# Decoder layer with expert retrieval: a third query buffer, kept score blocks, and the last blocks summed by tile

## The edit

Groups 1 and 2 have three buffers for the query weights, and the third is loaded when the mixing matmuls are done. The steps of the norm of all tiles in groups 1 and 2 (before: of the last tile of each) stand close together in VectorE's order, with no slots between. 36 blocks, not 32, are scored ahead of the sums; they are scored in the order 4 to 35, 0 to 3, so the four that are summed first are scored last, stay in their buffers and are neither stored nor loaded; scoring ahead ends at a later tick. For the first two tiles ScalarE scales all 8 one-hot tokens of a unit, where VectorE did 4 of them. The last four blocks are summed tile by tile and half by half, not block by block, and the joins of a tile wait for its own half. Some loads (the second gate buffer, the saved tokens) are issued later.

```diff
-PARTED = 32
-SHARED = NOH // 2
+PARTED = 36
+SHARED = (0, 0, NOH // 2)
+NLAST = 4
...
     if b < PARTED:
-        return TURN_AT[0] + 8 + (TURN_AT[2] - TURN_AT[0]) * (b - FIRST_PARTED) / (PARTED - FIRST_PARTED)
+        return TURN_AT[0] + 8 + (TURN_AT[2] + 44 - TURN_AT[0]) * (b - FIRST_PARTED) / (PARTED - FIRST_PARTED)
     if b < PARTED + LEAD:
-        return TURN_AT[2] + 14 + 9 * (b - PARTED)
+        return TURN_AT[2] + 56 + 4 * (b - PARTED)
...
+def scored_block(k):
+    if k < PARTED - NKEPT:
+        return k + NKEPT
+    return k - (PARTED - NKEPT) if k < PARTED else k
...
-    gaps = (1, 1.5, 2, 2.2, 2.4, 2.6, 4.5) if g and n == GTS[g] - 1 else (1, 2, 3, 4, 5, 6, 9)
+    gaps = (1, 1.5, 2, 2.2, 2.4, 2.6, 4.5) if g else (1, 2, 3, 4, 5, 6, 9)
...
+            elif hp >= 3:
+                sp.wait_ge(q_unit, HP * g + hp - 2)
+            r = hp % len(wq[g])
+            sp.dma_start(wq[g][r][:], a["wq"][hp]).then_inc(wq_in[r], 16)
...
                 sp.wait_ge(mixed, 2 * KTS[g])
+                load_query(g, 2)
                 load_keys(g)
...
-                sp.dma_start(ub[b % NUB][:], a["uT"][b]).then_inc(u_in[b % NUB], 16)
+                sp.dma_start(ub[b % NUB][:], a["uT"][scored_block(b)]).then_inc(u_in[b % NUB], 16)
...
-                if b < PARTED:
-                    if b >= NKEPT:
-                        sp.wait_ge(v_done, b - NKEPT + 1)
-                    else:
-                        sp.wait_ge(e_out[b], 16 * len(range(b, PARTED, NKEPT)))
+                if NKEPT <= b < PARTED:
+                    if b < 2 * NKEPT:
+                        sp.wait_ge(e_out[b % NKEPT], 16 * (PARTED // NKEPT - 1))
                     sp.dma_start(gel_kept[b % NKEPT][:], e_scr[b]).then_inc(v_in[b % NVB], 16)
...
-            for b in range(PARTED):
+            for b in range(PARTED - NKEPT):
...
-                    yield T_D - 9
+                    yield T_D - (9, 6)[q]
...
-            yield T_D - 7
+            yield sum_at(NK // 2)
             sp.wait_ge(share_step, 2 * DT)
...
-                for j in range(SHARED, NOH):
+                for j in range(SHARED[u // per], NOH):
...
-                yield T_END + i
+                yield T_END - 18 + i
...
-                dve.wait_ge(tile_done, i + 1)
                 for half in range(2):
                     cols = slice(half * HALF, (half + 1) * HALF)
+                    dve.wait_ge(tile_done, 2 * i + half + 1)
...
+            for i in range(DT):
+                for half in range(2):
+                    for b in range(NK - NLAST, NK):
+                        yield sum_at(NK - NLAST) + 6 * (2 * i + half) + b - NK + NLAST
...
+                        ins = nc.tensor.matmul(sum_bank(i, half)[:], dense_tile(b)[:, i * P:(i + 1) * P],
+                                               vb[b % NVB][:, half * HALF:(half + 1) * HALF], start=False, stop=b == NK - 1)
+                    ins.then_inc(tile_done, 1)
```

More of the change, by code:

```diff
@@ L133, in dense_at, with score_place @@
     if b < PARTED:
-        return TURN_AT[0] + 8 + (TURN_AT[2] - TURN_AT[0]) * (b - FIRST_PARTED) / (PARTED - FIRST_PARTED)
+        return TURN_AT[0] + 8 + (TURN_AT[2] + 44 - TURN_AT[0]) * (b - FIRST_PARTED) / (PARTED - FIRST_PARTED)
     if b < PARTED + LEAD:
-        return TURN_AT[2] + 14 + 9 * (b - PARTED)
+        return TURN_AT[2] + 56 + 4 * (b - PARTED)
     return sum_at(b - LEAD) + 5
+def scored_block(k):
+    if k < PARTED - NKEPT:
+        return k + NKEPT
+    return k - (PARTED - NKEPT) if k < PARTED else k
+def score_place(b):
+    if b < NKEPT:
+        return b + PARTED - NKEPT
+    return b - NKEPT if b < PARTED else b
 def hot_at(u):
@@ L342, in build @@
           for g in range(NG)]
-    wq = [[at(f"wq{g}{r}", ((82, 86), (48, 76), (8, 42))[g][r], [P, D]) for r in range(2)] for g in range(NG)]
+    wq = [[at(f"wq{g}{r}", kib, [P, D]) for r, kib in enumerate(((82, 86), (48, 76, 58.5), (8, 42, 38))[g])]
+          for g in range(NG)]
     wq_early = [at(f"wq_early{r}", 65 + 4 * r, [P, D]) for r in range(2)]
@@ L473, in down_count @@
     def down_count(b):
-        parted = len(range(b % NVB, min(b + 1, PARTED), NVB))
+        parted = len(range(b % NVB + NVB, min(b + 1, PARTED), NVB))
         return 16 * (b // NVB + 1 + parted)
@@ L507, in build @@
     k_in, wq_in, q_unit, q_copied, scored, s_copied, s_stored = (
-        sem("k_in"), [sem("wq_in0"), sem("wq_in1")], sem("q_unit"), sem("q_copied"), sem("scored"), sem("s_copied"),
+        sem("k_in"), [sem("wq_in0"), sem("wq_in1"), sem("wq_in2")], sem("q_unit"), sem("q_copied"), sem("scored"), sem("s_copied"),
         [sem("s_stored0"), sem("s_stored1")])
@@ L552, in query_weights @@
     def query_weights(g, hp):
-        return wq_early[hp - 2] if g == 0 and hp in (2, 3) else wq[g][hp % 2]
+        return wq_early[hp - 2] if g == 0 and hp in (2, 3) else wq[g][hp % len(wq[g])]
     def query_count(g, hp):
-        return 16 * (hp // 2 + (0 if hp >= 4 else 1)) if g == 0 else 16 * (HP // 2 * g + hp // 2)
+        if g == 0:
+            return 16 * (hp // 2 + (0 if hp >= 4 else 1))
+        r = hp % 3
+        return 16 * ((HP // 2 - 1 if r < 2 else 0) + len(range(r, HP, 3)) * (g - 1) + hp // 3 + 1)
     @block.sync
@@ L644, in load_query @@
                 return
-            if hp >= 2:
-                sp.wait_ge(q_unit, HP * g + hp - (3 if g == 0 and hp in (4, 5) else 1))
-            sp.dma_start(wq[g][hp % 2][:], a["wq"][hp]).then_inc(wq_in[hp % 2], 16)
+            if g == 0 and hp >= 2:
+                sp.wait_ge(q_unit, hp - (3 if hp in (4, 5) else 1))
+            elif hp >= 3:
+                sp.wait_ge(q_unit, HP * g + hp - 2)
+            r = hp % len(wq[g])
+            sp.dma_start(wq[g][r][:], a["wq"][hp]).then_inc(wq_in[r], 16)
         def load_keys(g):
@@ L709, in scoring @@
                 yield query_at(g, i) + query_len(g, i)
-                if i + 2 < HP:
-                    load_query(g, i + 2)
+                if i + len(wq[g]) < HP:
+                    load_query(g, i + len(wq[g]))
         def scores_out(g):
@@ L745, in down_in @@
                 sp.dma_start(vb[b % NVB][:], a["v"][b * P:(b + 1) * P]).then_inc(v_in[b % NVB], 16)
-                if b < PARTED:
-                    if b >= NKEPT:
-                        sp.wait_ge(v_done, b - NKEPT + 1)
-                    else:
-                        sp.wait_ge(e_out[b], 16 * len(range(b, PARTED, NKEPT)))
+                if NKEPT <= b < PARTED:
+                    if b < 2 * NKEPT:
+                        sp.wait_ge(e_out[b % NKEPT], 16 * (PARTED // NKEPT - 1))
                     sp.dma_start(gel_kept[b % NKEPT][:], e_scr[b]).then_inc(v_in[b % NVB], 16)
         def parted_out():
-            for b in range(PARTED):
+            for b in range(PARTED - NKEPT):
                 yield dense_at(b) + 7
                 sp.wait_ge(gel_done, b + 1)
-                sp.dma_start(e_scr[b], gel_kept[b % NKEPT][:]).then_inc(e_out[b % NKEPT], 16)
+                sp.dma_start(e_scr[scored_block(b)], gel_kept[b % NKEPT][:]).then_inc(e_out[b % NKEPT], 16)
         def gates_out():
@@ L926, in evacuate @@
                     act.wait_ge(k_saved[j % 2], 16 * (H // 2 * g + j // 2))
+                if j == 0 and g == NG - 1:
+                    act.wait_ge(q_unit, HP * g - 1)
                 nc.scalar.activation(keys[g][j % 2][:, old], bank, ACT.Copy).then_inc(evac, 1)
@@ L1023, in flipped @@
                 t = T0S[g] + n
-                yield norm_at(g, n + 1) + (9 if g and n == GTS[g] - 1 else 14)
+                yield norm_at(g, n + 1) + (9 if g else 14)
                 for half in range(2):
@@ L1457, in dense_hots @@
                                         ALU.is_equal).then_inc(hot_ready, 1)
[L1458 to L1464, removed]
+                shared = SHARED[i]
+                ins = nc.vector.tensor_tensor(hot_c[u % 2][:], turned_d[:, 1, own].unsqueeze(2).to_broadcast([P, NOH, P]),
+                                              spread_c, ALU.is_equal)
+                if shared:
+                    dve.wait_ge(hot_ready, u + 1)
+                    rows = hot_r[u % 2][:, 0:shared]
+                    mine = slice(NOH * c, NOH * c + shared)
+                    ins = nc.vector.tensor_tensor(rows, rows, turned_d[:, 2, mine].unsqueeze(2).to_broadcast([P, shared, P]),
+                                                  ALU.mult)
+                ins.then_inc(hot_step, 1)
         def dense_gates():
             for b in range(NK):
-                yield sum_at(b) - (5 if b < PARTED else 9)
-                dve.wait_ge(gel_done, b + 1)
-                if b < PARTED:
+                last = max(b - (NK - NLAST), 0)
+                yield sum_at(b - last) + last - (5 if b < PARTED else 9)
+                dve.wait_ge(gel_done, score_place(b) + 1)
+                if NKEPT <= b < PARTED:
                     dve.wait_ge(v_in[b % NVB], down_count(b))
@@ L1789, in flips @@
                 t = T0S[g] + n
```

(18 more changed lines are left out.)

## What the kernel has to compute

```python
q = (yb @ w_q).reshape(chunk, 8, 2, 128)                 # 8 heads, two halves
s = einsum('chpk,hpnk->chpn', q, sub_keys)               # 128 keys per half
s1, i1 = top_k(s[:, :, 0], 16); s2, i2 = top_k(s[:, :, 1], 16)
cand = s1[..., :, None] + s2[..., None, :]               # 16 x 16 sums
sc, ci = top_k(cand, 16)
idx = row * 128 + col                                    # one of 16384 experts
gate = softmax(sc)
act = gelu(einsum('ched,cd->che', u[idx], yb))
y_out = einsum('ched,cd->ce...', gate * act, v[idx])     # 128 experts per token
h = layer_norm(ALPHA * h + y_out)
```

## Where the time went without the edit

| what | value |
|---|---|
| median of 3 runs | 3205.89 us (3205.48 to 3210.61) |
| the profiled execution's own time | 3202.13 us |
| its span in the profile | 3200.3 us, 31439 instructions |
| PE, DVE, ACT, POOL busy | 90%, 78%, 29%, 29% of the span |
| DMA over the span | 1047.40 MB, mean 327 GB/s |
| chain that ended last | PE 62%, DVE 20%, DMA 11%, issue 4% |
| 1440 to 1520 us | PE 57.25 of 80 us, DMA share 0.99, 397 GB/s |
| 1680 to 1760 us | DVE 76.96 of 80 us, ACT 30.93, DMA share 0.61 |
| 1920 to 2000 us | PE 43.00 of 80 us, DVE 69.49, granted clock 0.79 |
| 2080 to 2160 us | PE 69.41 of 80 us, DMA share 0.97, 374 GB/s |

### One profiled run, no edit

How to read it: one execution, slowest core, us unless ns; L and a number is a source line. 1 busy time by engine, 2 the same in 40 slices (tenths; PEclk the granted TensorE clock), 3 DMA queues, 4 the chain that set the end, 5 groups by cost and what they waited for, 6 DMA issues and landing times.

```text
span 3200.3 us, 31439 instructions
## 1 busy us (share of the span) xinstructions
PE 2881.7 (90%) x9793; PEld 1691.7 (53%) x9793; DVE 2498.4 (78%) x5196; ACT 928.6 (29%) x2555; POOL 916.4 (29%) x866
## 2 busy tenths in 40 slices
PE   9999999987798899877988885889999999999997
PEld 7785666543454555533555554334455555555553
DVE  2115678889998999899879998678777887877777
ACT  2311456611225656311133434111112111111110
POOL 1101234523333444433000012223233333333331
PEclk9999999998898999988999987899999999999999
DMA  5735889899998889899446468999999999999994
GB/s 188 250 112 195 322 302 339 321 390 386 419 402 320 327 312 332 342 403 397 170 160 215 172 235 332 397 374 386 394 406 395 397 403 409 403 400 402 388 399 196
DMA packets 225445, 1047.40 MB, mean 327 GB/s; under 512 B 23424, under 2 KB 70016, under 8 KB 141440
## 3 DMA queue, kind: packets, MB, share of 16 engines
q0 software_dynamic: 92160, 671.13, 53.6%
q1 hardware_dynamic: 132112, 374.13, 31.7%
q10 hardware_dynamic: 1008, 0.14, 0.0%
HBM read 995.50 MB, written 49.81 MB: 327 GB/s over the span
## 4 chain that ended last, share of the span: by engine, by line
PE 62%; DVE 20%; DMA 11%; issue 4%; ACT 2%; SPq 1%; POOL 0%; DVEq 0%; POOLq 0%; ACTq 0%
PE w_ps L1875 15%; PE r_o L1889 12%; PE w_ps L1643 12%; PE w_ps L1889 6%; DVE z_e L1530 5%; DVE ring L1572 4%; DMA ring<-uv,idx 4%; PE r_o L1821 4%; PE r_o L1643 4%; DMA gel_kept<-e_scr 2%; DVE hot_r L1456 2%; DMA ub<-uT 2%; PE w_ps L1689 1%; PE w_ps L1821 1%; PE r_o L1728 1%
## 5 line engine op out<-in xcount | busy, mean ns | idle before, releaser
L899 POOL DMA_INDIRECT ring<-uv,idx x640 | 758.7, 1185 | 1969.1 <-DVE z_e L1530 1902.9
L1530 DVE SCALAR_TENSOR_TENSOR z_e<-ring,coef,z_e 128x1024 f32<-128x1024 f32 x640 | 818.9, 1279 | 209.7 <-ACT coef L1131 209.3
L1572 DVE CUSTOM_DVE_ANT_0 ring<-ring,ytok 128x1024 f32<-128x1024 f32 x640 | 778.3, 1216 | 21.6 <-DMA ring<-uv,idx 21.2
L1875 PE MATMUL w_ps<-yT,ub 128*128 128x384 f32 x2048 | 690.9, 492 | 7.2 <-DMA ub<-uT 7.2
L1875 PEld LDWEIGHTS w_ps<-yT,ub 128*128 128x128 f32 x2048 | 393.0, 193 | 297.0 <-issue 52.4
L1643 PE MATMUL w_ps<-x,w 128*128 128x384 f32 (+1 forms) x1632 | 484.6, 444 | 8.0 <-DMA x<-xT 5.9
L1643 PEld LDWEIGHTS w_ps<-x,w 128*128 128x128 f32 x1632 | 301.7, 191 | 145.8 <-issue 25.0
L1889 PE MATMUL r_o<-vb,gel_d 128*128 128x512 f32 x768 | 345.2, 592 | 0.0
L1108 ACT ACTIVATE gel_d<-w_ps 128x384 f32<-128x384 f32 x96 | 47.0, 490 | 774.3 <-PE w_ps L1875 774.3
L1127 ACT ACTIVATE gel<-dot 128x2 f32<-128x2 f32 x320 | 64.0, 200 | 625.7 <-DVE dot L1572 625.1
L1889 PEld LDWEIGHTS r_o<-vb,gel_d 128*128 128x128 f32 x768 | 145.9, 190 | 164.3 <-issue 140.1
(11 more groups left out here) (247 smaller groups left out, 3279.8 us busy)
## 6 DMA issues: line engine op xcount, KB each, us to landing
w<-w_in SPq DMA_DIRECT2D x132, 512.0 KB
ub<-uT SPq DMA_DIRECT2D x128, 512.0 KB
vb<-v SPq DMA_DIRECT2D x128, 512.0 KB
g_scr<-stage_g SPq DMA_DIRECT2D x12, 2048.0 KB, 7.2
gq<-g_scr SPq DMA_DIRECT2D x16, 1536.0 KB, 21.3
wq<-wq SPq DMA_DIRECT2D x46, 512.0 KB
wc<-w_branch SPq DMA_DIRECT2D x24, 768.0 KB, 5.6
wo<-w_out SPq DMA_DIRECT2D x24, 512.0 KB, 11.1
```

The source lines that it names most:

```text
L899: nc.gpsimd.indirect_dma_start(out=ring[t % RING][:], out_offset=None, in_=a["uv"], in_offset=bass.IndirectOffsetOnAxis(ap=idx[:, slot:slo ...
L1530: nc.vector.scalar_tensor_tensor(z[n % 2][:], ring[t % RING][:, D:], coef[:, slot:slot + 1], z[n % 2][:], ALU.mult, ALU.add).then_inc(vsum ...
L1572: nc.vector.tensor_tensor_reduce(ring[r][:, 0:D], ring[r][:, 0:D], y_of(n)[:], 1.0, 0.0, ALU.mult, ALU.add, dot[:, slot:slot + 1]).then_in ...
L1875: ins = nc.tensor.matmul(dense_bank(b)[:, 0:DENSE], ub[b % NUB][:, c], yT[2][c // 4][:, c % 4, :], start=c == 0, stop=c == DC - 1)
```

## Forecast, written ahead of the run

Each place had its own bound: weight waits, VectorE, stored-block loads, then TensorE without a gap, and joins. Gains of 14 + 12 + 7 + 14 + 7 = 54 us, less 3, gave 51 us, so 3155 us, range 3125 to 3190.

## Measured

The edit saved 0.72% of the run time.

The changed kernel takes 3184.53 us (4 runs, 3174.81 to 3188.78) against 3206.12 us (4 runs): a ratio of 0.9928, 95% interval 0.9902 to 0.9954. Ten more runs on another chip gave 0.9939 (0.9916 to 0.9962). So it is faster by 20 to 23 us; 51 us were forecast.

What follows compares the result with a forecast made beforehand.

Steps and rivals of the forecast that it cites:

- Scaling: During the one-hot products, VectorE nearly always busy: two of three tiles lose their scalings, some 21 us; 12 us counted.
- Four blocks ahead: Before the first sum: scoring four more blocks takes 20.6 us out of the last stage into idle TensorE time; 14 counted.
- Query buffer: Third group's query stage: a third buffer removes most of TensorE's two weight waits, 13.6 and 7.7 us; 14 us taken.
- closed-up norms: Closing up the norms should bring nothing, since the same slots, bound by gathers, are still to be done.
- First sum: The first four sums no longer wait for stored blocks, 7.6 us on the chain; 7 us taken.
- end: At the kernel's end, joins of the first two tiles move under the last sums: 8.5 us, of which 7 counted.
- loads that meet: Around the first sum, loads now meet; 3 us taken off the gain.
- Transfers: Queues at share 1.02 and 406 GB/s must fit the same gathers into less time, so 14 of 20.6 us counted.
- forecast's rival: Transfers already pace the last stage; added scores delay the first sum, ending at about 3226 us; chance of slower 0.07.

## Looking back

### Why the prediction was half right

The direction was right, the size was not: 51 us forecast, 20 to 23 us measured, with 3184.53 us near the slow end of the stated range. The main cause of the gain is two parts of the change, ScalarE's scaling for two tiles and four more blocks scored ahead. With both undone and all else kept, the kernel took 3208.57 us, a ratio of 1.0002 (0.9988 to 1.0015) to the kernel before; with the scaling alone (32 blocks ahead) it was 8 us faster than before, with the four blocks alone 16 us, by their ratios.

- **Scaling, forecast 12 us.** Right in kind. VectorE was busy 338.6 of the 346.0 us of the one-hot stage, and it lost 32 scalings of some 680 ns. The stage fell from 346.0 to 327.8 us and went back to 346.3 us with the scaling undone. What the whole kernel kept of these 18 us is not settled: 4 to 12 us by different pairs of runs, with intervals that overlap.
- **Four blocks ahead, forecast 14 of 20.6 us.** Right: with 32 blocks ahead and all else kept, the kernel was 11.5 us slower by ratios and 21 us by medians. Four blocks are scored where TensorE stood idle before the first sum. TensorE's timeline, the kernel before (start us, us, instruction, in brackets the idle time before it and what ended it):

```profile
2013.34 6.10 PE L1889 MATMUL r_o<-vb,gel_kept 128*128 128x512 f32 x8 [30.82 <-DVE gel_kept L1475]
```

  The changed kernel, four scores and the first sum:

```profile
1968.04 15.65 PE L1901 MATMUL w_ps<-yT,ub 128*128 128x384 f32 x48
1984.72 5.43 PE L1901 MATMUL w_ps<-yT,ub 128*128 128x384 f32 x16 [1.03 <-DMA ub<-uT]
1993.63 6.62 PE L1915 MATMUL r_o<-vb,gel_kept 128*128 128x512 f32 x8 [3.48 <-DMA vb<-v]
```

- **Query buffer, forecast 14 us.** This is the step that failed first. The forecast took two pieces of the chain, 13.6 and 7.7 us of transfer, as TensorE's waits. These pieces start when the buffer comes free and last until the load has landed; TensorE's own idle time there was 3.35 and 1.13 us, and for most of the rest it ran other matmuls. The timeline of TensorE in the kernel before shows it in brackets:

```profile
1505.63 7.02 PE L1821 MATMUL w_ps<-yT,wq 128*128 128x384 f32 x16
1516.00 2.49 PE L1821 MATMUL r_o<-yT,wq 128*128 128x384 f32 x4 [3.35 <-DMA wq<-wq]
...
1531.57 1.56 PE L1821 MATMUL r_o<-yT,wq 128*128 128x384 f32 x4 [1.13 <-DMA wq<-wq]
```

  In the second group of tiles the five waits for weights before (24.5 us) became one of 20.2 us. SyncE issues its loads in a fixed order, and there it held at a load that waits until tokens are stored: 32.7 us, before 18.0 us. The weight loads stood behind it. SyncE in the changed kernel:

```profile
776.38 0.45 SPq L727 DMA_DIRECT2D y_scr<-zn  x1
809.58 0.33 SPq L606 DMA_DIRECT2D pw<-pool_w  x1
809.95 0.91 SPq L668 DMA_DIRECT2D wq<-wq  x2
```

  With two buffers and the old norms put back the ratio was 0.9927, and the first sum came at 1993.49 us against 1993.67 us, so the buffer and the closed-up norms together bring nothing that can be measured.
- **First sum, 7 us, and end, 7 us, less 3 us for loads that meet.** These failed too. Together with the buffer they are 25 of the 51 us, and with only these parts of the change left nothing was measured (the ratio of 1.0002). The time from the last one-hot product to the first sum did fall, from 30.8 to 25.4 us; but then the fifth block's stored scores are not there and TensorE waits 6 to 9 us, where it waited 0.97 us before. The end, from the last matmul, fell only from 19.1 to 17.4 us. The joins already began 3.3 us ahead of the last matmul's end before the change, and now begin 5.0 us ahead of it, at 3150.61 us. By an estimate from TensorE's timeline (eight matmuls from 3133.71 us on, with one wait of 0.82 us) the first tile's sums were done at about 3138 us, but VectorE first finishes the last slots and their norm.
- **Transfers, taken off with 6 us in the four blocks' term.** They weigh more: gathers of 4 KB in place of 8 KB after the first sum made the changed kernel 54 us faster. Some 38 us of this lie in the sums of the stored blocks, where the same matmuls took 231.3 us with full and 193.0 us with short rows. The changed kernel has 36 us of idle TensorE from first to last sum, before 25 us. The forecast's rival, in which transfers alone set the pace and removed TensorE work is worth nothing, falls by the four blocks, which are worth 11.5 to 21 us with full rows and 16 to 20 us with short ones.

The Trainium skill, page "DMA: Bandwidth & Descriptors", section "Issuing engines are not separate DMA queues", says that transfers of all issuing engines share the same DMA engines and interleave. The runs agree: shortening only the gathers, which GpSimd issues, took TensorE's idle time in the last stage, mostly for stored scores and expert rows that SyncE loads, from 36 to 3 us.

What stays open: how much of an earlier first sum reaches the end of the kernel, and how much of the longer wait belongs to each moved load. With 36 blocks ahead ScalarE's scaling made the first sum 23.0 us earlier and the traced span 23.9 us shorter; with 32 blocks it made the first sum 22.2 us earlier and the traced span only 8.5 us shorter, for the stretch behind it grew by 13.6 us. Single executions differ by more than these gaps, so one trace of each does not settle it. The loads were not tried one by one, but for the tokens.

### What to carry to other kernels

Price a load on the chain by the idle time of the engine that waits for it, not by the length of the transfer's piece; and look at what stands before that load in its queue before giving it another buffer. Look for the part of a stage in which transfers hold the engine up: here full queues cost some 38 us in the sums of the stored blocks and nothing from 2800 to 3080 us, so an average over the stage hides where bytes must fall. Taking work off TensorE still paid in this stage, while moving the tokens' load only moved the wait. A join does not move earlier than the work planned before it on its engine, even when its input is there: 3150.61 against about 3138 us.

### What the hardware showed that was not expected

Full queues alone did not hold TensorE up. From 2800 to 3080 us it was busy for all of 280 us at a granted clock of 1.00, with a DMA share of 1.01 and 407 GB/s. In the sums of the stored blocks, 1993.6 to 2224.9 us, it was busy 202.7 of 231.3 us at a mean granted clock of 0.94, with 390 GB/s. A stored block brings 704 KB for each 5.15 us of TensorE, a block in turn 1024 KB for each 10.3 us: 140 against 102 GB/s beside the gathers, by an estimate from the tiles' sizes and these times. That this difference is the reason was not tried. The waits cost more than their length: over the whole stretch the granted clock was 0.98 with them and 1.00 with short rows, and busy time was 1126.0 us against 1108.7 us for the same matmuls. The rate stayed at 383 to 392 GB/s over this stage in all full-row kernels. The Trainium skill, page "Perfetto Trace Analysis", section "Roofline", gives about 435 GB/s as the bound of one core's 16 DMA engines; no fortieth of a span (some 80 us) in any run here came above 420 GB/s.

Also, the changed kernel's runs spread over 32 us (3169 to 3201 us), those of the kernel before over 20 us on the same chip. With short rows four runs lay within 2.3 us with 36 blocks, but within 12.8 us with 32, so what the spread depends on is not shown.
